# First stage of a two-block model: token rows loaded before the modulation weights, thin products split over four column groups of TensorE, shift and scale applied in place

## The edit

The row tiles are loaded ahead of the four pieces of modulation weights, which get a buffer each (the fourth in `V`, not yet in use) and come in the order shift and scale of the first four channel blocks, shift and scale of the last four. Norm, scaling and turning go by three groups of rows (context, two of four x tiles), and turned rows are copied to `XT` unmodulated. An ada product has its eight channel blocks split over four groups of 32 columns of the array, with weights padded by zeros to 32 columns; a product with `group_sum` (a 0/1 matrix) adds the four parts and turns them. Scale and shift are applied to `XT` in place by channel block: DVE takes six of the eight blocks of x, ACT two and all of the context. The gate products are split in the same way, their parts copied to SBUF and summed with `group_sum` behind the first value tile. The gate weights come as an input of their own, packed on the host. GpSimd's fills also wait for `xm_ve`, the last in-place pass of DVE.

```diff
...
     t.xl = sb("x_rows", [P, TT, D])
     t.cl = sb("ctx_rows", [P, 2, D])
     t.junk = sb("junk", [P, D])
-    t.ada = sb("ada_rows", [2, 2 * D])
+    t.ada = sb("ada_rows", [P, 4, 512])
     t.H = sb("H", [P, TT, D_M], at=mix)
     behind_h = free
     t.KT = sb("KT", [P, NH, TA])
     t.QT = sb("QT", [P, NH, T])
     t.V = sb("V", [P, NC, NH, DH + 1])
+    behind_v = free
+    t.ada_w3 = sb("ada_w3", [P, KD * 512], at=made["V"])
+    t.silu_pad = sb("silu_padded", [P, KD, 32])
+    free = behind_v
     t.COL = sb("COL", [P, NC, 32])
     behind_lstm = free
...
     t.m0 = sb("m0", [36, NC, 1])
     t.lnscale = sb("lnscale", [36, 1])
-    t.wg = sb("w_gates", [P, KD, 16])
...
     head_rows = lambda h: slice(64 * (h % 2), 64 * (h % 2) + 64)
+    ROWS1 = [(t.cl, j, TT + j) for j in range(2)] + [(t.xl, j, j) for j in range(TT)]
+    GROUPS1 = ((0, 2), (2, 6), (6, 10))
+    ADA1 = (0, 2, 1, 3)
+    ada_w = [as_cols(w) for w in t.wslot + [t.ada_w3]]
+    by_dve = lambda k: k not in (2, 5)
     STEPS = TT + 2
...
     def sync_program(sp):
-        sp.dma_start(t.ident[:, :], C["ident"]).then_inc(*landed("constants", 0))
-        sp.dma_start(t.cond[0:8, :], rows_of(A["c"])).then_inc(*landed("constants", 1))
-        sp.dma_start(t.cond[8:16, :], A["c_ctx"].rearrange("(r p) -> r p", p=P)).then_inc(*landed("constants", 2))
+        sp.dma_start(t.cond[0:8, :], rows_of(A["c"])).then_inc(*landed("cond", 0))
+        sp.dma_start(t.cond[8:16, :], A["c_ctx"].rearrange("(r p) -> r p", p=P)).then_inc(*landed("cond", 1))
+        sp.dma_start(t.ident[:, :], C["ident"]).then_inc(*landed("ident"))
+        for j in range(2):
+            sp.dma_start(t.cl[:, j, :], tile_of(ctx_rows, j)).then_inc(*landed(f"rows{TT + j}", "norm1"))
+        for j in range(TT):
+            sp.dma_start(t.xl[:, j, :], tile_of(x_rows, j)).then_inc(*landed(f"rows{j}", "norm1"))
         sp.dma_start(t.params1[0:8, :], rows_of(A["g_norm1"])).then_inc(*landed("constants", 3))
         sp.dma_start(t.params1[8:16, :], rows_of(A["g_norm2"])).then_inc(*landed("constants", 4))
...
         sp.dma_start(t.bgates[:, :], A["b_gates"].rearrange("o k h -> (k h) o")).then_inc(*landed("bgates"))
+        for u, n in enumerate(ADA1):
+            sp.dma_start(ada_w[u], w_ada[:, :, halves(n)]).then_inc(*landed(f"ada_w{u}"))
+        sp.dma_start(t.wg[:, :, 0:16], A["w_gates"]).then_inc(*landed("w_gates"))
+        sp.wait_ge(*at("ada_filled", 0))
+        sp.dma_start(as_cols(t.wslot[0]), w_in[:, :, OFF_V:OFF_V + 512]).then_inc(*landed("wslot0", "v"))
+        for n in range(2):
+            sp.wait_ge(*at("ada_filled", 1 + n))
+            sp.dma_start(as_cols(t.wslot[1 + n]), w_in[:, :, OFF_QK + n * 512:OFF_QK + (n + 1) * 512]).then_inc(*landed(f"wslot{1 + n}", "qk"))
+        sp.wait_ge(*at("rows_turned", 2, KD - 1))
+        sp.dma_start(RS, C["reset"]).then_inc(*landed("reset"))
         sp.dma_start(t.ga1b[:, :], row_of(A["b_ada"][:, 2 * D:3 * D])).then_inc(*landed("b_ada_rows", 0))
         sp.dma_start(t.ga2b[:, :], row_of(A["b_ada"][:, 5 * D:6 * D])).then_inc(*landed("b_ada_rows", 1))
...
         sp.wait_ge(*at("gate_rows"))
         sp.wait_ge(*at("gates_zeroed"))
...
     def tensor_program(pe):
-        pe.wait_ge(*at("constants"))
-        pe.wait_ge(*at("cond_silu"))
-        for i, (src, n) in enumerate(((t.silu_rows, 16), (t.params1, 64), (t.params2, 72), (t.params3, 76))):
+        def turn_params(i):
+            src, n = ((t.silu_rows, 16), (t.params1, 64), (t.params2, 72), (t.params3, 76))[i]
             b, free = take(("params", i), ("columns", i))
             pe.wait_ge(*free)
             pe.transpose(psum[b][:, 0:n], src[:, :], t.ident[0:n, 0:n]).then_inc(*up("params_turned", i))
+        def turn_group(g):
+            r0, r1 = GROUPS1[g]
+            pe.wait_ge(*at("rows_scaled", r1 - 1))
+            for k in range(0, KD, 1 if g else 2):
+                b, free = take(("xt", g, k), ("xt_ve" if g and k % 2 else "xt_ac", g, k))
+                pe.wait_ge(*free)
+                for i in range(4):
+                    src, j, _ = ROWS1[r0 + (i if g else i % 2)]
+                    mm = pe.transpose(psum[b][:, blocks(i)], src[:, j, blocks(k if g else k + i // 2)], t.ident[:, :])
+                mm.then_inc(*up("rows_turned", g, k))
+        pe.wait_ge(*at("ident"))
+        pe.wait_ge(*at("cond_silu"))
+        turn_params(0)
+        turn_group(0)
+        turn_group(1)
+        pe.wait_ge(*at("constants"))
+        for i in range(1, 4):
+            turn_params(i)
+        turn_group(2)
         pe.wait_ge(*at("columns", 0))
-        for n in range(4):
-            b, free = take(("ada", n), ("ada_rows", n))
+        for u in range(4):
+            b, free = take(("ada", u), ("ada_rows", u))
             pe.wait_ge(*free)
...
+            pe.wait_ge(*at(f"ada_w{u}"))
+            for n in range(2):
+                for g in range(4):
+                    k = 2 * g + n
+                    mm = pe.matmul(psum[b][32 * g:32 * g + 32, :], t.silu_pad[:, k, :], ada_w[u][:, k, :], start=n == 0, stop=n == 1, tile_position=(0, 32 * g))
+            mm.then_inc(*up("ada_filled", u))
+            if u % 2:
+                b, free = take(("ada_cols", u // 2), ("mod1", u // 2, "cols"))
                 pe.wait_ge(*free)
-                for j in range(nj):
-                    mm = pe.transpose(psum[b][:, blocks(j)], src[:, j0 + j, blocks(k)], t.ident[:, :])
-                mm.then_inc(*up("rows_turned", i))
+                pe.wait_ge(*at("ada_rows", u))
+                for v in range(2):
+                    for j in range(4):
+                        o = 8 * v + 2 * j
+                        mm = pe.matmul(psum[b][:, o:o + 2], t.ada[:, u - 1 + v, blocks(j)], t.group_sum[:, 0:2], start=True, stop=True)
+                mm.then_inc(*up("ada_cols", u // 2))
         pe.wait_ge(*at("w_gates"))
...
+        pe.wait_ge(*at("wg_pad"))
+        pe.wait_ge(*at("xm_ctx", KD - 1))
+        pe.wait_ge(*at("xm_ac"))
+        pe.wait_ge(*at("xm_ve"))
+        for c, cols in SPANS:
+            b, free = take(("gate_parts", c), ("gate_parts", c))
             pe.wait_ge(*free)
-            for k in range(KD):
-                mm = pe.matmul(psum[b][0:16, 0:n], t.wg[:, k, :], t.XT[:, k, c:c + n], start=k == 0, stop=k == KD - 1)
-            mm.then_inc(*up("gates_filled", c))
+            for n in range(2):
+                for g in range(4):
+                    k = 2 * g + n
+                    mm = pe.matmul(psum[b][32 * g:32 * g + 32, 0:cols], t.wg[:, k, :], t.XT[:, k, c:c + cols], start=n == 0, stop=n == 1, tile_position=(0, 32 * g))
+            mm.then_inc(*up("gate_parts_filled", c))
         def value_rows(j):
...
         for j in range(NC - 2):
             value_rows(j)
+            if j == 0:
+                for c, cols in SPANS:
+                    b, free = take(("gates", c), ("gate_rows", c))
+                    pe.wait_ge(*free)
+                    pe.wait_ge(*at("gate_parts", c))
+                    pe.matmul(psum[b][0:16, 0:cols], t.group_sum[:, 0:16], gate_parts(c), start=True, stop=True).then_inc(*up("gates_filled", c))
         pe.wait_ge(*at("packed"))
         b, free = take(("col",), ("col",))
         pe.wait_ge(*free)
...
     def scalar_program(ac):
         filled = lambda *fill: psum[bank_of[fill]]
-        ac.wait_ge(*at("constants"))
+        ac.wait_ge(*at("cond"))
         ac.activation(t.silu_rows[:, :], t.cond[:, :], ACT.Silu).then_inc(*up("cond_silu"))
...
+        def squares(g):
+            r0, r1 = GROUPS1[g]
+            for n in range(r0, r1):
+                src, j, row = ROWS1[n]
+                ac.wait_ge(*at(f"rows{row}", "norm1"))
+                if n:
+                    ac.wait_ge(*at("squares", n - 1))
+                ac.activation(t.junk[:, :], src[:, j, :], ACT.Square, accum_out=t.small[:, n:n + 1]).then_inc(*up("squares", n))
+            ac.wait_ge(*at("norm1_ms", g))
+            ac.activation(t.small[:, 32 + r0:32 + r1], t.small[:, 16 + r0:16 + r1], ACT.Sqrt).then_inc(*up("norm1_sd", g))
+        squares(0)
+        squares(1)
+        for k in range(0, KD, 2):
+            ac.wait_ge(*at("rows_turned", 0, k))
+            ac.copy(t.XT[:, k:k + 2, 0:NCTX], filled("xt", 0, k)[:, :].rearrange("p (k n) -> p k n", k=2)).then_inc(*up("xt_ac", 0, k))
+        squares(2)
+        for g in (1, 2):
+            c = SPANS[g][0]
+            for k in range(0, KD, 2):
+                ac.wait_ge(*at("rows_turned", g, k))
+                ac.copy(t.XT[:, k, c:c + 512], filled("xt", g, k)[:, :]).then_inc(*up("xt_ac", g, k))
+        ac.wait_ge(*at("xt_ac"))
+        ac.wait_ge(*at("xt_ve"))
+        for k in range(KD):
+            if k % 4 == 0:
+                ac.wait_ge(*at("mod1", k // 4))
+            if not by_dve(k):
+                o = t.XT[:, k, NCTX:TA]
+                ac.activation(o, o, ACT.Identity, scale=t.mod1[:, 0, k:k + 1], bias=t.mod1[:, 1, k:k + 1]).then_inc(*up("xm_ac", k))
```

(139 more changed lines are left out.)

6 lines of the change are left out of this document (removed).

## The computation

```python
mx = (silu(c) @ w_ada + b_ada)[:, None, :]          # c: 1 x 1024, w_ada: 1024 x 6144
sh1, sc1, ga1, sh2, sc2, ga2 = split(mx, 6)
mc = silu(c_ctx) @ w_ada + b_ada                    # csh1, csc1 likewise
pc = modulate(rmsnorm(ctx, g_norm1), csh1, csc1) @ w_in    # ctx: 256 x 1024
px = modulate(rmsnorm(x, g_norm1), sh1, sc1) @ w_in        # x: 1024 x 1024
# modulate(h, shift, scale) = h * (1 + scale) + shift
# of each p: columns q, k (1024), v (512), gates (16): inputs of the bidirectional mLSTM,
# then everything else of both blocks, all in float32
```

## The kernel as it stood

| | |
|---|---|
| time before, median of 3 runs | 2111.99 us (2110.34 to 2112.32) |
| the profiled execution's own time | 2105.83 us |
| its span | 2104.5 us |
| mean granted TensorE clock | 0.956 |
| TensorE matmul busy | 1932.9 us (92%) |
| VectorE busy | 1249.2 us (59%) |
| ScalarE busy | 839.9 us (40%) |
| GpSimd busy | 236.2 us (11%) |
| bytes moved by DMA | 340.64 MB, mean 162 GB/s |

### One profiled run, no edit

The page is one execution under the profiler, slowest core; times in us unless marked ns, Lnnn a source line. Parts: engine busy times, 40 slices in busy tenths (PEclk is TensorE's granted clock), DMA queues, the critical chain, the costliest instruction groups (busy, mean ns, idle before and its releaser), DMA issues.

```text
span 2104.5 us, 21352 instructions
## 1 busy us (share of the span) xinstructions
PE 1932.9 (92%) x8634; PEld 1460.3 (69%) x8634; DVE 1249.2 (59%) x1452; ACT 839.9 (40%) x1096; POOL 236.2 (11%) x113
## 2 busy tenths in 40 slices
PE   5999978789999998974999999999968999999998
PEld 1444548778766666853788888888856888876786
DVE  1248858952222123437798898989863385884335
ACT  3221135321011013152778787888853323424210
POOL 0100015200000000003013312122110000300003
PEclk9999989899999999986999999999987999999999
DMA  7311030441111014163799999999974111101312
GB/s 283 127 44 56 24 103 2 163 140 41 41 60 60 0 40 161 50 258 122 267 389 397 391 397 397 392 400 387 394 240 144 41 41 40 41 20 41 130 70 80
DMA packets 103300, 340.64 MB, mean 162 GB/s; under 512 B 9057, under 2 KB 42821, under 8 KB 78626
## 3 DMA queue, kind: packets, MB, share of 16 engines
q1 hardware_dynamic: 92354, 312.44, 38.8%
q0 software_dynamic: 4608, 16.78, 3.1%
q10 hardware_dynamic: 6240, 10.05, 1.3%
HBM read 313.79 MB, written 25.21 MB: 161 GB/s over the span
## 4 chain that ended last, share of the span: by engine, by line
PE 71%; DVE 9%; ACT 3%; DMA 2%; issue 1%; ACTq 0%; DVEq 0%
PE bank L914 7%; PE bank L916 7%; PE bank L915 7%; PE bank L794 5%; PE bank L957 4%; PE bank L958 4%; PE bank L959 4%; PE bank L696 3%; PE bank L697 3%; PE bank L695 3%; PE bank L1099 2%; PE bank L1100 2%; PE bank L1098 2%; PE bank L836 1%; PE bank L837 1%
## 5 line engine op out<-in xcount | busy, mean ns | idle before, releaser
L1873 DVE TENSOR_TENSOR expert_w_lo<-wslot,expert_w_hi 128x2048 fp32r<-128x2048 f32 x188 | 422.1, 2286 | 17.7 <-ACT expert_w_hi L1354 17.7
L1354 ACT CAST expert_w_hi<-wslot 128x2048 fp32r<-128x2048 f32 x192 | 356.6, 1912 | 25.6 <-DMA wslot<-in_experts 25.4
L914 PE MATMUL bank<-expert_w_hi,expert_xT_hi 128*128 128x512 f32 x512 | 202.2, 395 | 5.4 <-DVE expert_xT_lo L1877 5.4
L916 PE MATMUL bank<-expert_w_hi,expert_xT_lo 128*128 128x512 f32 x512 | 200.5, 392 | 0.0
L915 PE MATMUL bank<-expert_w_lo,expert_xT_hi 128*128 128x512 f32 x512 | 200.2, 391 | 0.0
L957 PE MATMUL bank<-XFT_hi,block_w_hi 128*128 128x512 f32 x416 | 171.1, 411 | 5.1 <-DVE block_w_lo L1914 3.7
L958 PE MATMUL bank<-XFT_lo,block_w_hi 128*128 128x512 f32 x416 | 166.5, 400 | 0.0
L959 PE MATMUL bank<-XFT_hi,block_w_lo 128*128 128x512 f32 x416 | 166.4, 400 | 0.0
L695 PE MATMUL bank<-XT_hi,slot_part 128*128 128x512 f32 x320 | 131.4, 411 | 0.0
L639 PE MATMUL bank<-XT,wslot 128*128 128x512 f32 (+1 forms) x320 | 125.8, 556 | 0.0
L696 PE MATMUL bank<-XT_lo,slot_part 128*128 128x512 f32 x320 | 125.3, 392 | 0.0
(11 more groups left out here) (413 smaller groups left out, 3652.0 us busy)
## 6 DMA issues: line engine op xcount, KB each, us to landing
wslot<-in_experts SPq DMA_DIRECT2D x192, 1024.0 KB, 9.6
wslot<-in_w_in SPq DMA_DIRECT2D x26, 1024.0 KB, 5.2
wslot<-in_w_ada SPq DMA_DIRECT2D x4, 2048.0 KB, 14.5
FT<-in_w_ada SPq DMA_DIRECT2D x8, 1024.0 KB, 6.6
wslot<-in_w_in SPq DMA_DIRECT2D x3, 2048.0 KB, 13.3
x_rows<-in_x SPq DMA_DIRECT2D x8, 512.0 KB, 12.6
H<-in_w_ada SPq DMA_DIRECT2D x4, 1024.0 KB, 5.4
wslot<-ld_rows SPq DMA_DIRECT2D x2, 2048.0 KB, 9.3
```

Of the source, the lines that this page charges most:

```text
L914: pe.matmul(bank[:, :], x_hi[:, kk, :], t.e_hi[r][:, k, :], start=kk == 0, stop=False)
L916: mm = pe.matmul(bank[:, :], x_lo[:, kk, :], t.e_hi[r][:, k, :], start=False, stop=kk == KD - 1)
L1354: ac.copy(t.e_hi[r][:, :, :], e_raw[r]).then_inc(*up("e_hi", n))
L1873: ve.tensor_tensor(t.e_lo[r][:, :, :], e_raw[r], t.e_hi[r][:, :, :].bitcast(F32), ALU.subtract).then_inc(*up("e_lo", n))
```

## Expected

Value products (55.20 us) cannot shorten, only start earlier: weights at 39.5 + 3.6 + 0.7 + 2 + 0.6 + 3.5 + 6 = 56 us; 86.2 - 56 - 2.2 = 28 us gained. Predicted 2084 us, 8 in 10 within 2075 to 2095.

## On the chip

Run time went down by 1.4%.

The changed kernel takes 2080.94 us (2078.78 to 2084.57, 4 runs) against 2111.16 us: ratio 0.9861, interval 0.9842 to 0.988, or 25 to 33 us less. The gain is clear of noise, and the prediction of 2084 us and its range hold. The profiled executions stand 24 us apart (spans of 2104.5 and 2080.7 us), the medians 30 us: the profiled execution of the kernel before, 2105.83 us, was quicker than any of the four timed runs it is compared with here.

A forecast was written before the change was run, and what follows sets the result against it.

The forecast's parts named there:

- everything behind that start move forward whole: After the value products start: what follows has only data dependences and moves forward whole; value products stay 55.20 us.
- the wait for the gate chain behind the value rows: End of the value stage: the gate chain still waits for the third value row on ACT, keeping its distance.
- The forecast gain: Start of the value products: from 86.2 us, less 56 and 2.2 us for the gates' sums, 28 us gained.
- The gate products: Ahead of the value products: the gates' 24 quarter products take about 6 us instead of 19, ending at 56 us.
- The last ada product: Behind the weight stream: last weights (13.6 MB at 397 GB/s) arrive near 39.5 us, then the product costs about 3.6 us.
- The in-place passes of the second half: Ahead of the gate products: modulating half the columns, three DVE passes and one ACT pass, about 3.5 us.
- the sums that make its columns: Between the last ada product's copy and the columns: small sums, 2 us.
- norm, scaling and turning under the weight stream: First stage: with rows loaded first, this work lies under the weight stream of 34 us.
- GpSimd's fills: Beside the gate chain: fills, some 6 us long, end before the chain needs them.
- The rival of the half clock: TensorE, nearly idle until 45 us, keeps clock 0.50 through value products, 55 us more: 2139 us; chance of slower 0.03.

## Looking back

### Why the prediction was right, and where a term was off

**The main cause of the gain is the split of the thin products over four column groups.** With ada and gate products put back into one group of 32 columns, the kernel with the new order took 2115.19 us, 0.2% more than the kernel before: nothing of the gain was left. With only the gate products put back it took 2093.36 us in one run. With both products split (in quarters) but the old order, the modulation weights ahead of the rows, and scale and shift applied on the way out of PSUM as in the kernel before, it took 2093.45 against 2110.55 us, 17 us of gain. That kernel also keeps the grouped norm and the early loads of gate and value weights, which were not tried by themselves, but its trace bounds them: its value products start 17.35 us earlier than before, 14.55 of it because the gate products take 4.50 us (at a granted clock of 1.00) instead of 19.05 (at 0.91, which is 17.3 at 1.00 by an estimate from the two), and all else is the other 2.8. Without the early load of the value weights, which landed at 74.0 us before, the short gate products would have ended 2.3 us ahead of them, by an estimate from the trace before. The full change beside it took 2084.05 us: the new order with its in-place passes gives the other 9 us, and gives them only because the ada products are short (in one group they end 20 us later in that order).

**The start of the value products sets the rest, and the rest moves with it, within a few microseconds.** The prediction had everything behind that start move forward whole. The value products start at 60.22 us (57.15 in a second trace of the changed kernel) instead of 86.18, the mLSTM's scan at 275.52 (272.17) instead of 298.79, and the wait for the gate chain behind the value rows stayed at 3.3 us, as forecast. Behind the scan's start 1805 us follow in the trace before and the first one after, but 1809.8 in the second: 3.3 us ahead at the scan, it ended 1.3 us later. So part of the closeness of the hit is luck. The forecast gain was 28 us; the scan starts 23.3 and 26.6 us earlier in the two traces, while the medians of the timed runs lie 30.2 and 26.5 us apart.

**The gate products: forecast 6 us instead of 19.** Measured 5.86 us at a mean granted clock of 0.76 and 6.95 at 0.64 in the two traces of the changed kernel, and 4.50 at 1.00 in the old order; in one group 19.7 to 20.2. The estimate came from quarter products of the router further on in the kernel before, eight in 3.6 us at clock 0.50. The Trainium skill, "TensorEngine Tiling (Array Packing)", section "Theoretical Speedup", gives "Up to 4×" where the small dimension is at most 32. This case's traces agree: at a granted clock of 1.00 an ada product takes 1.92 us in quarters and 7.03 us in one group, 3.7 times as long.

**The last ada product: forecast 3.6 us behind weights landed at 39.5.** The landing was mis-sized: 41.7 us in the trace after (issued at 21.04, 20.7 to land). The sum had 13.6 MB at 397 GB/s and counted nothing for the 12 small loads queued between rows and weights; from 17 to 20 us, about where the stream passes from rows to weights, the queue moved only 308 GB/s, and 387 to 389 for most of the time behind. That the small loads are what slowed it was not tried. The product itself took 1.92 us at clock 1.00 and 3.08 us where the clock fell in that stretch. The two errors nearly cancel where the clock stayed up: in the second trace the gate products end at 57.2 for a forecast of 56.

**The in-place passes of the second half and the sums that make its columns: forecast 3.5 and 2 us.** Measured 3.2 us (51.02 to 54.23, the end of the last pieces on ScalarE) and 1.9 us.

**The order pays only with short products.** The prediction put norm, scaling and turning under the weight stream as the first source of the gain and named no condition. The runs show one: with rows first, all ada products stand in TensorE's order behind the last turned rows (33 us), so as single-group products of 7 us each they end at 63.6 us instead of 43.5 (47.7 in the trace in which the clock fell). The sum was right because it priced them as quarters.

**GpSimd's fills: the prediction only said that they end in time.** They do, 60.6 us against 70.35 for the DMA that needs them. What the wait buys went unmentioned: in the kernel without that wait the last three DVE passes took 5.82 us instead of 2.26 and the gate products started 2.8 us later than in a trace with equal times ahead; in whole times this is within the spread (2084.32 against 2080.94 and 2084.05).

**The rival of the half clock did not come.** It took TensorE as nearly idle until 45 us and its clock as 0.50 through the value products. TensorE was busy 15.7 of the 20 us from 20 to 40; the clock is at 0.54 from 50 to 55 us, but back at 1.00 in 60 to 65 us, and a value row takes 6.9 us as before.

### What to carry to other kernels

A product with few output rows costs as much of TensorE as a full one (16 matmuls over 512 columns took 7.03 us with 2 output rows and 6.9 with 128); where it stands on the path, split its contraction over column groups, and price it from a row of such a product in the same kernel. Moving work under a load stream pays only if what must then follow the stream is short, so reorder and shorten together, and test each alone. Hold GpSimd's fills back from a stretch in which DVE's SBUF passes stand on the path; the traces show 2.8 us for it here, the whole times nothing.

### What the runs showed of the hardware

DVE passes from SBUF to SBUF (128x1024, float32) and GpSimd fills that ran beside each other slowed each other: three passes took 5.82 instead of 2.26 us, two of the four fills 1.70 instead of 1.16, and ScalarE's pass in the same stretch stayed at 1.23. The Trainium skill, "SBUF — State Buffer", section "SBUF: two separate sides", tells of a port pair that the two engines share under an exclusive lock, while ScalarE never waits on anyone. The trace agrees in who slows whom, down to ScalarE's unchanged pass; that it is this lock, no run shows.

The granted clock of one stretch differed between two executions of the same kernel, 0.52 and 1.00 from 40 to 45 us. With the turning ahead of it, whose clock differed too (0.67 and 0.86 from 30 to 35 us), it put the start of the value products 3.1 us apart, and the rest of the program took the difference back (1805.2 and 1809.8 us behind the scan's start). A single trace of such a stretch is not enough to size a step of a few microseconds.
